# Routing a mixture-of-experts layer from the raw residual, and picking expert 0's rows on the chip

## The chip, the cores and the metric

The kernel runs on one core of one Trainium2 chip. The metric is the device time of one launch in microseconds (us); lower is better. Before the change three runs took 1797.56, 1800.13 and 1800.36 us (median 1800.13).

## The reference

One inference step of a two-layer decoder, all in float32: 256 prompt tokens and 32 sample tokens (8 sequences of 4), 288 tokens in all, with 1024 channels. Layer 0 is a convolution module and a dense SwiGLU, layer 1 is sparse attention over a paged cache and a mixture of experts (MoE). The change lies between the attention's output projection and the first expert:

```python
def rmsnorm(x, g):
    y = x32 * lax.rsqrt(jnp.mean(x32 * x32, axis=-1, keepdims=True) + EPS)
    return (y * g.astype(jnp.float32)).astype(x.dtype)

# layer 1, after attention: o @ w_out is added to the stream h
xn = rmsnorm(h, norm_ffn[1])
h = h + moe_ffn(xn, ...)

def moe_ffn(x, w_router, wg, wu, wd):
    logits = (xf @ w_router).astype(jnp.float32)          # 288 x 8
    top_v, top_i = lax.top_k(logits, 2)
    top_w = jax.nn.softmax(top_v, axis=-1)
    for e in range(8):                                     # 1024 -> 2816 -> 1024 each
        out = out + combine[:, e:e + 1] * swiglu(xf, wg[e], wu[e], wd[e])
```

Each token goes to two of eight experts. RMSNorm multiplies a token's row by one positive number (one over its root mean square) and each channel by a gain; the first doesn't change which two logits of a token are the largest.

## The kernel before

The program is written engine by engine, with an instruction stream for each of TensorE (PE), VectorE (DVE), ScalarE (ACT), GpSimd (POOL) and SyncE (SP). Each stream runs in the order in which it is written, and the streams meet at named semaphores. Nothing is reordered by a scheduler. Tokens lie in three tiles of 128, 128 and 32. The stream h is held transposed (`hT`: 128 channels of each of 8 chunks on the partitions, 288 tokens in the free dimension).

The work around the change, in order:

1. Output projection (`START["wout"]`, four slots of 256 output channels, matmuls recorded under `linear`, L1565). After each slot DVE adds the result to `hT` (L1390). The PE's count `slot_used` after each slot also frees that slot of the weight ring for SP.
2. RMSNorm number 3 (`norm(3, sqM)`): DVE squares (L1110), PE sums over channels with a matrix of ones (L1534), ACT takes the root (L732), DVE inverts it (L1102) and scales the eight chunks into `xnT` (L1105).
3. Router: 24 matmuls with 8 columns give the logits in token rows (L2003). DVE ranks each token's logits and marks the two largest in `mk8` (L1399 to L1410). PE counts, with a triangular matrix `before`, how many earlier tokens chose each expert (L2019, L2022). From that DVE works out for every token the two rows of a DRAM scratch, `xg_scratch`, to which its normalized row goes (`ridI`, ready at L1448), the order of the other seven experts by load, and a flag that says whether some expert got more rows than its capacity (`CAPS`, 96 for expert 0).
4. Meanwhile PE turns `xnT` (L2009) and `hT` (L2032) into token rows; ACT copies them out as `Xn` and `hN`.
5. POOL scatters `Xn` to `xg_scratch` in six indirect DMAs (L711). When all six have landed, ACT's queue reads the 128 rows of expert 0 back (`next_rows(0)`, L1005), PE transposes them (`rows_in`, L2038), ACT copies them out as `XeT` (L1002), and PE starts expert 0 (`fewer`, L2119). ACT at once asks for the next expert's rows (`next_rows(1)`).
6. Every expert streams 33 weight slots of 1 MB through a ring of 11 slots that SP fills in order (`expert_slots`, L616). The first 11 slots of expert 0 are asked for during and after step 1; slot 11 and those behind it wait until the PE has used up earlier ones (`gu_mm`): slot 11 waits for the end of the first two of expert 0's eleven column groups.
7. If the flag is set, all engines run two more rounds over the eight experts. At the end POOL gathers the results (L717), and DVE and ACT add, normalize and store them.

## Time and profile before

| what | value |
|---|---|
| median of three runs | 1800.13 us |
| profiled execution, its own time | 1797.2 us |
| its span | 1795.5 us |
| PE busy | 1648.5 us (92%) |
| DVE / ACT / POOL busy | 385.3 (21%) / 278.9 (16%) / 137.9 us (8%) |
| DMA, mean over the span | 268 GB/s |
| last output projection matmul ends | 954.25 us |
| first matmul of expert 0 starts | 1000.55 us |

The times of the trace run from the start of the span. The profiled execution took 1.7 us more than its span, and lies 2.9 us under the median of the runs. A busy share over the whole span says little here, because the stages have different limits: in the stretch between the last two rows of the table no engine is busy throughout.

### The profile page before, as it was taken

The numbers are of one execution on the slowest core, as the hardware profiler recorded it, in microseconds if no ns is written. First come the engines' busy times: TensorE is split into PE (matmuls) and PEld (weight loads), VectorE is DVE, ScalarE is ACT, GpSimd is POOL, SyncE is SP. The second block draws the span as 40 slices with busy tenths as digits, with TensorE's granted clock in tenths as the row PEclk, the third lists the DMA queues.
The fourth block names the chain that finished last, engine by engine and source line by source line (L and its number), as shares of the span: only waits on it lengthen the run. The fifth ranks groups of instructions, "written<-read, shape, count | busy, mean of one in ns | idle before, by whom it ended". The sixth has DMA issues, their size and how long they took to land.

```text
span 1795.5 us, 43071 instructions
## 1 busy us (share of the span) xinstructions
PE 1648.5 (92%) x19124; PEld 1208.8 (67%) x19124; DVE 385.3 (21%) x842; ACT 278.9 (16%) x610; POOL 137.9 (8%) x198
## 2 busy tenths in 40 slices
PE   7989999799999899998987799889997999999982
PEld 5789997577777778666666455479554569845541
DVE  2999011200000301665514000000000000001002
ACT  2310001100000011555412110100010100001011
POOL 0272000300000001122200000000000000000001
PEclk9999999899999999999998899999998999999997
DMA  9666656594475461669865599998999998889995
GB/s 262 169 191 190 190 190 213 181 359 131 139 300 180 133 154 66 271 218 295 281 160 214 210 367 390 393 382 291 382 353 400 384 396 318 338 307 357 394 390 196
DMA packets 275149, 481.76 MB, mean 268 GB/s; under 512 B 33072, under 2 KB 149690, under 8 KB 274584
## 3 DMA queue, kind: packets, MB, share of 16 engines
q1 hardware_dynamic: 245216, 396.72, 64.0%
q0 software_dynamic: 13120, 45.15, 7.3%
q10 hardware_dynamic: 16632, 37.15, 5.5%
q8 instruction: 152, 2.49, 0.6%
q14 instruction: 29, 0.24, 0.0%
HBM read 446.33 MB, written 40.98 MB: 271 GB/s over the span
## 4 chain that ended last, share of the span: by engine, by line
PE 49%; issue 44%; ACT 3%; DVE 2%; ACTq 1%; DMA 1%; POOL 0%; POOLq 0%; DVEq 0%
PE ps L1565 17%; PE ps L1624 9%; PE ps L1719 5%; PE ps L1741 2%; PE ps L1906 2%; PE ps L1764 2%; PE ps L1825 1%; PE ps L1917 1%; PE ps L1973 1%; PE ps L1821 1%; PE ps L1534 1%; ACT arena L967 1%; PE ps L1856 1%; PE ps L1838 1%; ACT arena L976 1%
## 5 line engine op out<-in xcount | busy, mean ns | idle before, releaser
L1565 PE MATMUL ps<-arena 128*128 128x288 f32 x1216 | 304.1, 414 | 1.8 <-ACT arena L837 1.1
L1565 PEld LDWEIGHTS ps<-arena 128*128 128x128 f32 x1216 | 235.2, 194 | 68.4 <-ACT arena L837 1.5
L2119 PE MATMUL ps<-arena 128*32 128x256 f32 x4224 | 249.4, 388 | 21.1 <-DMA arena<-in_moe_w_up 20.0
L2119 PEld LDWEIGHTS ps<-arena 128*32 128x32 f32 x4224 | 136.4, 111 | 114.6 <-issue 31.8
L2066 PE MATMUL ps<-arena 128*128 128x128 f32 x1408 | 159.2, 276 | 6.4 <-DMA arena<-in_moe_w_gate 6.4
L1624 PE MATMUL ps<-arena 64*64 64x128 f32 x4096 | 160.1, 311 | 5.1 <-issue 5.0
L2066 PEld LDWEIGHTS ps<-arena 128*128 128x128 f32 x1408 | 158.8, 193 | 7.3 <-issue 7.3
L1624 PEld LDWEIGHTS ps<-arena 64*64 64x64 f32 x4096 | 155.4, 249 | 9.5 <-issue 8.8
L2153 PE MATMUL ps<-arena 128*32 128x256 f32 x2640 | 149.1, 380 | 12.7 <-DMA arena<-in_moe_w_down 12.7
L1482 DVE TENSOR_TENSOR arena<-arena,ps 64x256 f32<-64x256 f32 (+2 forms) x66 | 32.5, 492 | 501.7 <-ACT arena L1040 501.7
L2153 PEld LDWEIGHTS ps<-arena 128*32 128x32 f32 x2640 | 82.7, 109 | 74.7 <-DMA arena<-in_moe_w_down 19.0
L1148 DVE SCALAR_TENSOR_TENSOR arena<-arena 128x256 f32<-128x256 f32 x240 | 120.2, 587 | 0.0
L1719 PE MATMUL ps<-arena 128*128 128x288 f32 x352 | 85.7, 405 | 1.5 <-DVE arena L1188 1.5
L518 POOL DMA_DIRECT2D arena<-in_cache_kv x64 | 45.2, 712 | 469.1 <-PE ps L1797 351.8
L1719 PEld LDWEIGHTS ps<-arena 128*128 128x128 f32 x352 | 66.4, 189 | 20.9 <-DVE arena L1188 2.0
L2076 PE MATMUL ps<-arena 128*128 128x512 f32 x176 | 76.1, 592 | 0.2
L717 POOL DMA_INDIRECT arena<-yg_scratch,arena x6 | 5.5, 921 | 782.5 <-ACTq L1069 781.0
L2076 PEld LDWEIGHTS ps<-arena 128*128 128x128 f32 x176 | 33.2, 189 | 41.9 <-issue 41.9
L1033 ACT ACTIVATE arena<-ps 128x128 f32<-128x128 f32 (+2 forms) x66 | 20.1, 304 | 232.6 <-PE ps L2096 232.6
L1472 DVE TENSOR_TENSOR arena<-arena,ps 128x256 f32<-128x256 f32 x22 | 9.3, 421 | 212.8 <-ACT arena L1018 212.8
L2138 PE MATMUL ps<-arena 128*32 128x256 f32 x960 | 54.9, 380 | 0.0
L963 ACT ACTIVATE arena<-ps 128x1024 f32<-128x1024 f32 x40 | 38.8, 1022 | 50.7 <-PE ps L1906 50.7
(348 smaller groups left out, 1359.1 us busy)
## 6 DMA issues: line engine op xcount, KB each, us to landing
arena<-in_moe_w_gate SPq DMA_DIRECT2D x88, 1024.0 KB, 13.8
arena<-in_moe_w_up SPq DMA_DIRECT2D x88, 1024.0 KB, 12.5
arena<-in_moe_w_down SPq DMA_DIRECT2D x88, 1024.0 KB, 12.2
arena<-in_cache_kv SPq DMA_DIRECT2D x176, 256.0 KB, 5.7
arena<-in_cache_kv POOLq DMA_DIRECT2D x80, 256.0 KB, 7.3
xg_scratch<-arena POOLq DMA_DIRECT2D x26, 512.0 KB, 17.6
arena<-in_conv_w_pw SPq DMA_DIRECT2D x12, 1024.0 KB, 13.1
arena<-in_ffn_w_gate SPq DMA_DIRECT2D x11, 1024.0 KB, 11.9
```

The source lines that it names most:

```text
L518: eng.dma_start(dst, src).then_inc(sem(key_sem(pr, u)), 16)
L963: sc.activation(view(key_slot(g // 10, g % 10), 2, 512), ps[:, bk:bk + 2, :], ACT.Copy)\
L1148: ins = v.scalar_tensor_tensor(out=o, in0=f, scalar=tap, in1=o, op0=ALU.mult, op1=ALU.add)
L1565: ins = mm(dst, w[:, k, c * P:(c + 1) * P], rhs[:, k, :], start=(k == 0), stop=(k == KD - 1))
L1624: ins = mm(ps[64 * kvi:64 * kvi + 64, 2 * (b % 2) + r, 0:P], x[rows, kvi, :, d], w1d[rows, kvi, (d + 32 * r) % HD, :], start=(d == 0), sto ...
L1719: ins = mm(ps[:, c, 0:T], w[:, kk, c * P:(c + 1) * P], Hf[:, 2 * k + kk, :], start=(k == 0 and kk == 0), stop=(k == 10 and kk == 1))
L1741: mm(ps[0:n, bk + t, 0:KVC], xnT[:, k, t0:t0 + n], w[:, k, :], start=(k == 0), stop=(k == KD - 1))
L2066: ins = mm(dst, w[k][:, c * P:(c + 1) * P], XeT[:, k, :], start=(k == 0), stop=(k == KD - 1))
L2076: ins = mm(ps[:, 4 + c, :], He[:, 2 * k + kk, :], w[:, kk, 512 * c:512 * (c + 1)], start=(k == 0 and kk == 0), stop=(k == 10 and kk == 1))
L2119: ins = mm(ps[quarter(j), bk, 0:2 * P], XeT[:, k, quarter(g)], pair[m][k], start=(k == 0), stop=(k == KD - 1), skip_group_check=True)
L2138: ins = mm(ps[quarter(j), bk, 2 * P:4 * P], XeT[:, k, quarter(2)], (held, pair)[r][m][k], start=(k == 0), stop=(k == KD - 1), skip_group_c ...
L2153: ins = mm(ps[quarter(j), 4 + g, 0:256], rows(g, k, kk), w[:, kk, 256 * j:256 * (j + 1)], start=(k == 0 and kk == 0), stop=(k == 10 and kk ...
```

## The change

The router no longer waits for the norm. Its weights are multiplied by the gain `norm_ffn` once, far ahead (DVE), and the logits are made from `hT` itself: the first half of the router's matmuls and of the transposes of `hT` into token rows are put between the third and the fourth slot of the output projection, the other half behind it. Each token's factor, one over its root mean square (`rcol`), now comes from the token rows: ACT squares them with a sum along the row, in two halves. It is applied later, in the softmax's exponent, in the rows that are scattered, and for expert 0 in the selection below. The whole of `norm(3)` in the transposed layout is gone, as are the transposes of `xnT`.

Expert 0's rows no longer go through DRAM. For each token its place in expert 0 (`at0`, or -1) is compared with a row of column numbers, which gives a 0/1 matrix scaled by `rcol` (`chosen`, tokens by 96 places). PE multiplies `chosen` (as the weight) with the token rows `hN` (streamed, 512 columns at a time), ACT copies the 96 rows out to `Ye`, PE transposes them, and DVE multiplies by the gain on the way to `XeT`. The scatter remains for the other experts. Its rows are now made by DVE (`hN` times `rcol` times a broadcast of the gain, `gainF`), after `XeT`. ACT asks for the second expert's rows in the middle of expert 0, at its group 5, and no longer ahead of it.

```diff
@@ POOL
-            gp.wait_ge(sem("wout_done"), 1)
-            gain = a["norm_final"]
-            gp.dma_start(gam, ...)
+            gp.wait_ge(sem("o_mm"), PAIRS)
+            for dst, gain in ((gainF, a["norm_ffn"][1]), (gam, a["norm_final"])):
+                gp.dma_start(dst, ...).then_inc(sem("gam_in"), 16)
@@ ACT
-            act.wait_ge(sem("wout_done"), 1)
-            norm(3)
-            for t, (t0, n) in enumerate(TILES):
-                act.wait_ge(sem("xr_mm"), t + 1)
-                sc.activation(Xn[0:n, t, :], ps[0:n, bk:bk + 2, :]..., ACT.Copy).then_inc(sem("xr_ev"), 1)
+            sc.activation(small[:, 7:8], ident[:, 0:1], ACT.Sqrt)
+            for half in range(2):
+                for t, (t0, n) in enumerate(TILES):
+                    act.wait_ge(sem("hn_mm"), 3 * half + t + 1)
+                    rows, cols = ps[0:n, (1, 4)[half] + t, :], slice(512 * half, 512 * half + 512)
+                    sc.activation(hN[0:n, t, cols], rows, ACT.Copy).then_inc(sem("hn_ev"), 1)
+                    sc.activation(Xn[0:n, t, cols], rows, ACT.Square, accum_out=halfsq[0:n, t, half:half + 1])\
+                      .then_inc(sem("hn_sq"), 1)
+            act.wait_ge(sem("norm_sq"), KD + 5)
+            sc.activation(rcol, ssq, ACT.Sqrt, scale=1.0 / D, bias=eps).then_inc(sem("norm_root"), 1)
             act.wait_ge(sem("rt_max"), 1)
             for t, (t0, n) in enumerate(TILES):
-                ins = sc.activation(pe8[0:n, t, :], lg[0:n, t, :], ACT.Exp, bias=m8[0:n, t, 0:1])
+                ins = sc.activation(pe8[0:n, t, :], lg[0:n, t, :], ACT.Exp, bias=m8[0:n, t, 0:1], scale=rcol[0:n, t:t + 1])
             ins.then_inc(sem("rt_exp"), 1)
-            for t, (t0, n) in enumerate(TILES):
-                act.wait_ge(sem("hn_mm"), t + 1)
-                sc.activation(hN[0:n, t, :], ps[0:n, bk:bk + 2, :]..., ACT.Copy).then_inc(sem("hn_ev"), 1)
+            sc.activation(small[:, 7:8], ident[:, 0:1], ACT.Silu)
+            for half in range(2):
+                act.wait_ge(sem("hn_mm"), 7 + half)
+                sc.activation(Ye[0:C0, 512 * half:512 * half + 512], ps[0:C0, 4 + half, :], ACT.Copy).then_inc(sem("hn_ev"), 1)
...
-            act.wait_ge(sem("xg_out"), 6 * 16)
-            next_rows(0)
-            rows_in(1)
-            next_rows(1)
...
+                    if n == 0 and u == 5:
+                        act.wait_ge(sem("xg_out"), 6 * 16)
+                        next_rows(1)
@@ DVE
+            v.tensor_tensor(wr, wr, vec[:, FFN1:FFN1 + KD].unsqueeze(2).to_broadcast([P, KD, NE]), ALU.mult)
...
-            ins.then_inc(sem("wout_done"), 1)
-            dve.wait_ge(sem("wout_done"), 1)
-            norm(3, sqM)
+            v.memset(Hs[0:64], 0.0)
...
             count = ps[:, 0, 24:32]
+            link(v.scalar_tensor_tensor(out=at0, in0=pfx[:, :, 0], scalar=1.0, in1=mk8[:, :, 0], op0=ALU.add, op1=ALU.mult))
+            link(v.tensor_scalar(at0, at0, -1.0, None, ALU.add))
+            dve.wait_ge(sem("hn_sq"), 6)
+            v.tensor_tensor(ssq, halfsq[:, :, 0], halfsq[:, :, 1], ALU.add).then_inc(sem("norm_sq"), 1)
+            dve.wait_ge(sem("norm_root"), 4)
+            link(v.reciprocal(rcol, rcol))
+            for t, n in tiles:
+                ins = v.tensor_scalar(chosen[0:n, t, :], ps[0:n, 7, 0:C0], at0[0:n, t:t + 1], rcol[0:n, t:t + 1],
+                                      ALU.is_equal, ALU.mult)
+            ins.then_inc(sem("norm_out"), 1)
+            v.tensor_tensor(m8[:, :, 0:1], m8[:, :, 0:1], rcol.unsqueeze(2), ALU.mult).then_inc(sem("rt_max"), 1)
...
             v.tensor_copy(ridI, rid.rearrange("p t j -> p (t j)")).then_inc(sem("rid_ready"), 1)
+            dve.wait_ge(sem("xt_mm"), 1)
+            turned = ps[:, 6:8, :].rearrange("p a (b c) -> p (a b) c", c=P)
+            v.tensor_tensor(XeT[:, :, 0:C0], turned[:, :, 0:C0],
+                            vec[:, FFN1:FFN1 + KD].unsqueeze(2).to_broadcast([P, KD, C0]), ALU.mult).then_inc(sem("xe_ev"), 1)
+            dve.wait_ge(sem("gam_in"), 32)
+            for t, n in tiles:
+                v.scalar_tensor_tensor(out=Xn[0:n, t, :], in0=hN[0:n, t, :], scalar=rcol[0:n, t:t + 1], in1=gainF[0:n, :],
+                                       op0=ALU.mult, op1=ALU.mult).then_inc(sem("xr_ev"), 1)
@@ PE
+            def route(k0, k1):
+                for k in range(k0, k1):
+                    if k % 2 == 0:
+                        pe.wait_ge(sem("norm_out"), NO + k // 2 + 1)
+                    for t, (t0, n) in enumerate(TILES):
+                        ins = mm(ps[0:n, 0, 8 * t:8 * t + 8], hT[:, k, t0:t0 + n], wr[:, k, :], ...)
+                return ins
+            def rows_turned(half):
+                for t, (t0, n) in enumerate(TILES):
+                    for c in range(4):
+                        ins = tr(ps[0:n, (1, 4)[half] + t, c * P:(c + 1) * P], hT[:, 4 * half + c, t0:t0 + n], ident)
+                    ins.then_inc(sem("hn_mm"), 1)
             for j in range(4):
+                if j == 3:
+                    route(0, 4)
+                    rows_turned(0)
...
-            pe.wait_ge(sem("wout_done"), 1)
-            norm(3, sqM)
...
+            route(4, KD).then_inc(sem("rt_mm"), 1)
             rows_turned(1)
+            mm(ps[:, 7, 0:P], ones, before, start=True, stop=True)
             pe.wait_ge(sem("mk_ready"), 1)
...
-            pe.wait_ge(sem("xr_ev"), 1)
-            rows_turned(2)
...
+            pe.wait_ge(sem("hn_ev"), 6)
+            pe.wait_ge(sem("norm_out"), NO + 5)
+            for half in range(2):
+                for t, (t0, n) in enumerate(TILES):
+                    ins = mm(ps[0:C0, 4 + half, :], chosen[0:n, t, :], hN[0:n, t, 512 * half:512 * half + 512],
+                             start=(t == 0), stop=(t == 2))
                 ins.then_inc(sem("hn_mm"), 1)
+            for c in range(KD):
+                if c % 4 == 0:
+                    pe.wait_ge(sem("hn_ev"), 7 + c // 4)
+                ins = tr(ps[:, 6 + c // 4, (c % 4) * P:(c % 4) * P + C0], Ye[0:C0, c * P:(c + 1) * P], ident[0:C0, 0:C0])
+            ins.then_inc(sem("xt_mm"), 1)
```

How the streams read before and after, at the places that matter. A row of these lists is a line of the program, the operation, what it writes and reads (`ps` is PSUM, `arena` SBUF), the shape of the result and a count. First PE before, from the output projection (L1565) over the norm's sums (L1534), the router (L2003), the transposes (L2009, L2032), the counts (L2019, L2022) and the transposes of the rows read back (L2038):

```order
L1565 MATMUL ps<-arena 128x288 x64
L1534 MATMUL ps<-arena 128x288 x8
L2003 MATMUL ps<-arena 128x8 x16
L2003 MATMUL ps<-arena 32x8 x8
L2009 MATMUL ps<-arena 128x128 x16
L2019 MATMUL ps<-arena 128x8 x3
L2019 MATMUL ps<-arena 32x8 x3
L2022 MATMUL ps<-arena 128x8 x3
L2009 MATMUL ps<-arena 32x128 x8
L2032 MATMUL ps<-arena 128x128 x16
L2032 MATMUL ps<-arena 32x128 x8
L2038 MATMUL ps<-arena 128x128 x8
```

PE after, from the last chunk of the router's second half (L2019) on: transposes (L2027), the row of column numbers (L2041), the counts (L2047, L2050), the selection (L2056), the transposes of the 96 rows (L2062), and expert 0 (L2147).

```order
L2019 MATMUL ps<-arena 128x8 x2
L2019 MATMUL ps<-arena 32x8
L2027 MATMUL ps<-arena 128x128 x8
L2027 MATMUL ps<-arena 32x128 x4
L2041 MATMUL ps<-arena 128x128
L2047 MATMUL ps<-arena 128x8 x3
L2047 MATMUL ps<-arena 32x8 x3
L2050 MATMUL ps<-arena 128x8 x3
L2056 MATMUL ps<-arena 96x512 x6
L2062 MATMUL ps<-arena 128x96 x8
L2147 MATMUL ps<-arena 32x256 x64
```

The eight sums are gone, half of the router and of the transposes (12 and 12) have moved ahead of the projection's last slot, 24 transposes are left out, and six wide matmuls stand where the read back was.

ACT before, from the root of the norm (L732) to the rows read back (L1005) and copied out (L1002), with the semaphores that each instruction waits for:

```order
L732 ACT_TABLE_LOAD [waits norm_sum]
L732 ACTIVATE arena<-ps,arena 128x288 [waits wout_done]
L987 ACTIVATE arena<-ps 128x1024 [waits xr_mm] x2
L987 ACTIVATE arena<-ps 32x1024 [waits xr_mm]
L991 ACT_TABLE_LOAD
L991 ACTIVATE arena<-arena 128x8 [waits rt_max]
L991 ACTIVATE arena<-arena 128x8
L991 ACTIVATE arena<-arena 32x8
L997 ACTIVATE arena<-ps 128x1024 [waits hn_mm] x2
L997 ACTIVATE arena<-ps 32x1024 [waits hn_mm]
L1005 DMA arena<-xg_scratch 128x1024 [waits xg_out]
L1002 ACTIVATE arena<-ps 128x1024 [waits xt_mm]
```

ACT after, from the last tile's copy (L993) and square (L994) over the root (L997), the exponents (L1000) and a one-element Silu (L1002) to the copy of the selected rows (L1005) and expert 0's first activation (L1042):

```order
L993 ACTIVATE arena<-ps 32x512 [waits hn_mm]
L994 ACTIVATE arena<-ps 32x512
L997 ACTIVATE arena<-arena 128x3 [waits norm_sq]
L1000 ACT_TABLE_LOAD
L1000 ACTIVATE arena<-arena 128x8 [waits rt_max]
L1000 ACTIVATE arena<-arena 128x8
L1000 ACTIVATE arena<-arena 32x8
L1002 ACT_TABLE_LOAD
L1002 ACTIVATE arena<-arena 128x1
L1005 ACTIVATE arena<-ps 96x512 [waits hn_mm] x2
L1042 ACTIVATE arena<-ps 64x256 [waits gu_ev,gu_mm]
```

Two table loads now stand between the root and the copy of the selected rows; the read back is gone from this place. It stands later, in the middle of expert 0, again on ACT (L1012 asks for the second expert's rows, L1042 and L1035 are expert 0's own activations and copies):

```order
L1035 ACTIVATE arena<-ps 128x128 [waits ht_mm]
L1042 ACTIVATE arena<-ps 64x512 [waits gu_ev,gu_mm]
L1012 DMA arena<-xg_scratch 128x1024 [waits xg_out]
L1035 ACTIVATE arena<-ps 128x256 [waits ht_mm]
L1042 ACTIVATE arena<-ps 64x256 [waits gu_ev,gu_mm]
```

Whatever ACT has to do for expert 0 behind that wait stands still until the scatter has landed.

## Rows read from the trace of the kernel before

**Rows 1.** Windows between projection and expert 0; columns are named in the first line
```profile
core 0: us, PE busy (x) PEld busy (x) DVE busy (x) ACT busy (x) POOL busy (x), PEclk, DMA share, GB/s
923.90:954.30 30.40, 30.34 (x123) 23.40 (x121) 2.29 (x4) 0.00 (x0) 0.00 (x0) 0.98 0.38 121
968.00:974.00 6.00, 6.00 (x41) 5.95 (x42) 0.84 (x7) 0.00 (x0) 0.00 (x0) 0.50 1.05 387
978.40:987.00 8.60, 6.35 (x32) 5.07 (x32) 6.98 (x37) 6.04 (x8) 1.84 (x2) 0.60 0.06 26
987.00:997.00 10.00, 0.00 (x0) 0.00 (x0) 0.00 (x0) 0.00 (x0) 3.86 (x5) 0.65 0.72 266
```
**Rows 2.** Chain of waits in order of time: start us, us, engine, line
```profile
921.24 33.01 PE ps L1565 x128
...
956.57 4.14 PE ps L1534 x16
...
962.61 1.97 DVE arena L1102
...
977.54 0.87 PE ps L2022 x6
```
**Rows 3.** Timeline, 893 to 1014 us: start, duration, engine, line, operation, shapes
```profile
893.86 1.97 PE L1906 MATMUL ps<-arena 128*128 128x128 f32 x16
...
909.05 2.50 ACT L976 ACTIVATE arena<-ps 128x512 f32<-128x512 f32 x5
...
954.27 0.75 DVE L1390 TENSOR_TENSOR arena<-arena,ps 128x576 f32<-128x576 f32 x1 [7.00 <-PE ps L1565]
...
965.17 7.96 PE L2003 MATMUL ps<-arena 128*128 128x8 f32 x48 [4.47 <-DVE arena L1105]
...
973.07 3.52 PE L2009 MATMUL ps<-arena 128*128 128x128 f32 x16
973.24 0.17 DVE L1399 COPY arena<-ps 128x16 f32<-128x16 f32 x1 [5.09 <-PE ps L2003]
...
975.58 0.18 DVE L1410 TENSOR_SCALAR arena<-arena 128x24 f32<-128x24 f32 x1
...
976.43 1.11 PE L2019 MATMUL ps<-arena 128*128 128x8 f32 x12
...
978.77 0.17 DVE L1419 SCALAR_TENSOR_TENSOR arena<-ps,arena 128x8 f32<-128x8 f32 x1
...
980.44 1.28 ACT L991 ACT_TABLE_LOAD   x1
...
981.73 0.68 ACT L991 ACTIVATE arena<-arena 128x8 f32<-128x8 f32 x3
...
982.77 0.17 DVE L1448 CAST arena<-arena 128x6 int32<-128x6 f32 x1
...
985.69 0.91 DVE L1475 MEMSET arena<- 64x1024 f32 x1 [0.15 <-issue]
...
991.23 0.85 POOL L711 DMA_INDIRECT xg_scratch<-arena  x1 [0.30 <-issue]
994.20 0.35 ACTq L1005 DMA_DIRECT2D arena<-xg_scratch  x1
...
1000.55 8.60 PE L2119 MATMUL ps<-arena 128*32 128x256 f32 x128 [1.11 <-ACT arena L1002]
...
1013.27 0.37 SPq L616 DMA_DIRECT2D arena<-in_moe_w_up  x1
```
**Rows 4.** The page's costliest groups: line, operation, shapes, count, busy, mean ns
```profile
L2076 PE MATMUL ps<-arena 128*128 128x512 f32 x176 | 76.1, 592 | 0.2
```
**Rows 5.** Windows in the experts, columns as in the first group
```profile
1000.60:1013.30 12.70, 12.70 (x202) 6.85 (x206) 0.42 (x1) 1.88 (x4) 0.00 (x0) 0.88 0.12 41
...
1100.00:1200.00 100.00, 83.20 (x1171) 53.49 (x1164) 5.52 (x13) 9.35 (x26) 0.00 (x0) 0.95 1.04 391
```
**Rows 6.** Groups by line and shape, 1000 to 1795 us: busy us, mean ns
```profile
L1501 DVE SCALAR_TENSOR_TENSOR arena<-arena 128x1024 f32<-128x1024 f32 x4 | 5.1, 1285 | 38.3 <-DMA arena<-yg_scratch,arena 38.3
```

More of the change, by code:

```diff
@@ L341, in build @@
         ssq = take(3)
+        halfsq = take(3, 2)
+        rcol = take(3)
+        at0 = take(3)
         rkA = take(3, NE, NE)
@@ L344, in build @@
         HT = He.rearrange("p a b -> p (a b)")
+        C0 = CAPS[0]
+        chosen = HT[:, 0:3 * C0].rearrange("p (t c) -> p t c", t=3)
+        gainF = XeN
+        NO = 3 * KD
         key8 = take(NE)
@@ L1065, in _ @@
                 act.wait_ge(sem("y_put"), YPUT[NE] + 2 * NE * 48)
[L1066 removed]
+                act.wait_ge(sem("xe_in"), (3 * NE + 1) * 16)
             act.wait_ge(sem("y_put"), YPUT[NE])
[L1068 removed]
+            act.wait_ge(sem("xe_in"), (NE + 1) * 16)
             act.sem_inc(sem("y_all"), 1)
@@ L1389, in _ @@
                 dve.wait_ge(slot_used, START["wout"] + j + 1)
-                ins = v.tensor_tensor(hT[:, 2 * j:2 * j + 2, :], hT[:, 2 * j:2 * j + 2, :], ps[:, 2 * j:2 * j + 2, 0:T],
-                                      ALU.add)
-            ins.then_inc(sem("wout_done"), 1)
-            dve.wait_ge(sem("wout_done"), 1)
-            norm(3, sqM)
+                if j == 1:
+                    v.memset(halfsq, 0.0)
+                v.tensor_tensor(hT[:, 2 * j:2 * j + 2, :], hT[:, 2 * j:2 * j + 2, :], ps[:, 2 * j:2 * j + 2, 0:T],
+                                ALU.add).then_inc(sem("norm_out"), 1)
+            v.memset(Hs[0:64], 0.0)
             link(v.memset(lg, 0.0))
@@ L1474, in experts @@
                      .then_inc(sem("gu_ev"), 1)
-            link(v.memset(Hs[0:64], 0.0))
             def fewer(n, turn, ng):
@@ L1990, in _ @@
             pe.wait_ge(sem("ot_ev"), PAIRS)
+            def route(k0, k1):
[3 more added lines that the diff above has]
+                    for t, (t0, n) in enumerate(TILES):
+                        ins = mm(ps[0:n, 0, 8 * t:8 * t + 8], hT[:, k, t0:t0 + n], wr[:, k, :], start=(k == 0 and t == 0),
+                                 stop=(k == KD - 1), skip_group_check=True)
+                return ins
[4 more added lines that the diff above has]
+                    ins.then_inc(sem("hn_mm"), 1)
             for j in range(4):
+                if j == 3:
+                    route(0, 4)
+                    rows_turned(0)
                 w = slot(START["wout"] + j).rearrange("p (k n) -> p k n", k=KD)
@@ L1996, in _ @@
                 ins.then_inc(slot_used, 1 if j < 3 else 1 + M0 - NPRE)
-            pe.wait_ge(sem("wout_done"), 1)
-            norm(3, sqM)
-            for t, (t0, n) in enumerate(TILES):
-                for k in range(KD):
-                    operand(k)
-                    ins = mm(ps[0:n, 4, 8 * t:8 * t + 8], xnT[:, k, t0:t0 + n], wr[:, k, :], start=(k == 0),
-                             stop=(k == KD - 1))
-            ins.then_inc(sem("rt_mm"), 1)
-            def rows_turned(t):
-                t0, n = TILES[t]
-                for c in range(KD):
-                    ins = tr(ps[0:n, 2 * (t % 2) + c // 4, (c % 4) * P:(c % 4 + 1) * P], xnT[:, c, t0:t0 + n], ident)
-                ins.then_inc(sem("xr_mm"), 1)
-            rows_turned(0)
+            route(4, KD).then_inc(sem("rt_mm"), 1)
             rows_turned(1)
+            mm(ps[:, 7, 0:P], ones, before, start=True, stop=True)
             pe.wait_ge(sem("mk_ready"), 1)
@@ L2018, in _ @@
                     lhs = before[0:n, 0:n] if s == t else ones[0:m, 0:n]
[L2019 removed]
+                    mm(ps[0:n, 0, 8 * t:8 * t + 8], lhs, mk8[0:m, s, :], start=(s == 0), stop=(s == t))
             for s in range(3):
                 m = TILES[s][1]
[L2022 removed]
+                ins = mm(ps[:, 0, 24:32], ones[0:m, :], mk8[0:m, s, :], start=(s == 0), stop=(s == 2))
             ins.then_inc(sem("pfx_mm"), 1)
[L2024 to L2033 removed]
+            pe.wait_ge(sem("hn_ev"), 6)
[4 more added lines that the diff above has]
+                             start=(t == 0), stop=(t == 2))
+                ins.then_inc(sem("hn_mm"), 1)
+            for c in range(KD):
[3 more added lines that the diff above has]
+            ins.then_inc(sem("xt_mm"), 1)
             def rows_in(n):
[L2036 removed]
+                pe.wait_ge(sem("xe_in"), (n - 1) * 16)
                 for c in range(KD):
```

36 lines of the change are left out of this document (8 added, 28 removed).

## The prediction

> **What bounds the kernel now.** I read the windows first, because a share over the whole span mixes stages. In the output projection PE is busy for 30.34 of 30.40 us. Between it and the experts nothing is: from 978.4 to 987 PE works 6.35 of 8.6 us at a granted clock of 0.60, the transfers stand at 0.06 of their time, and from 987 to 997 no engine computes at all [rows 1]. The chain of waits then gives the order. The last projection matmul ends at 954.25 (921.24 + 33.01); norm, router, ranking and counting follow one after the other until 978.41 (977.54 + 0.87) [rows 2]. The timeline gives the rest: `ridI` at 982.94 (982.77 + 0.17), the last scatter issued at 992.08, the read back asked for at 994.20, the first matmul of expert 0 at 1000.55 [rows 3]. So 46.3 us lie between projection and expert 0, and all of them are on the path.
>
> What bounds the stage behind it decides whether an earlier start reaches the end. From 1100 to 1200 the transfers are at 1.04 and 391 GB/s while PE has work for 83.2 of 100 us [rows 5]: the weight stream leads there. But that stream stands still in the gap, since all 11 slots are full, and SP asks for the next slot at 1013.27, 12.7 us after expert 0 starts [rows 3]; from 1000.6 to 1013.3 the transfers are at 0.12 [rows 5]. That request waits for PE to finish two column groups. PE and stream are therefore released by the same event, and whatever moves expert 0 forward moves both.
>
> **The change, step by step.** I follow the path from 954.25 with the durations of this execution and put the start of expert 0, S, together.
>
> *Inserted into the projection:* 12 router matmuls and 12 transposes. The router took 7.96 us for 48, so 12 take 2.0; 16 transposes took 3.52, so 12 take at most 2.6 [rows 3]. Both were at a clock of 0.50 for the most part from 968 to 974 [rows 1]; 16 such transposes in the attention stage took 1.97, about half [rows 3]. The projection ran at 0.98 [rows 1], so I take half of 4.6: 2.3 us, and keep 4.6 as the other end. The projection ends at 956.55. Nothing waits there: the adds of slots 0 and 1 are long done.
>
> *Add, memset, router:* DVE adds the last slot (0.75) and now clears `Hs` (0.91 as measured at L1475) before it may read the logits [rows 3]; the second half of the router, 2.0 us at most and half of it beside the add, ends no later. The logits are read at 958.5 instead of 973.24. The removed norm (sums 4.14, root, a reciprocal of 1.97, eight scalings [rows 2]) needs no replacement here.
>
> *Ranking and counting:* unchanged. Ranking runs from 973.24 to 975.76, 2.52 us; counting from 976.43 to 978.41, 1.98 [rows 2, 3]. The second half of the transposes runs beside the ranking. That gives 961.0 and, with 0.1 for the handover, 963.1. At half clock 18 matmuls at the router's pace (7.96 / 48) would take 3.0, one us more.
>
> *Factor and selection matrix (new, DVE and ACT):* two copies take 0.36 as before (978.41 to 978.77); the 20 small dependent operations behind L1419 took 4.17 us, 0.21 each, and four are added (0.84) [rows 2, 3]. The root counts as one of the three exponents and a little, 0.3 [rows 3]. The three comparisons read 96 columns from PSUM: between 0.17 (an 8-column read) and 0.75 (576 columns) [rows 3], I take 0.3 each. Sum 2.4: 965.5. ACT's squares are done by then: copy 0.5 each [rows 3], square about 0.7, three pairs 3.7 us behind transposes that come out from 958.5 on.
>
> *Selection on PE (new):* six matmuls of 512 columns. 176 such took 76.1 us, 0.43 each at full clock [rows 4], so 2.6, or 5.2 at half. I take half clock, since in the gap before, the same sort of short work between waits was granted 0.50 and 0.60 [rows 1]: 970.7. A gain against these numbers is excluded, for the array has that many columns to stream; only the clock is open.
>
> *Copy, transposes, gain:* the second copy 0.5; four transposes 0.9 (0.22 each); DVE multiplies 768 elements per partition from PSUM, 0.75 x 768 / 576 = 1.0; handovers 0.2. S = 973.3. At full clock the sum would be 970.3, but DVE is still on the chain to `ridI` until 965.5 + 0.2 + 4.2 = 969.9, so 971.0.
>
> *The two table loads on ACT:* a load took 1.28 us and the exponent began 0.01 us after it [rows 3]. The first needs no semaphore and runs behind the root at 964.5, beside the comparisons; exponents 0.7, second load 1.3, the one-element Silu 0.2: ACT is free at 968.0, and the first half of the selection is out at 968.1. They cost nothing, by 0.1 us. The Silu load that stood at expert 0's start is only moved here.
> The Trainium skill says otherwise ("ScalarE: Activation LUTs", section "What ACT_TABLE_LOAD costs"): each switch of the table set costs a drain of about 1.38 us beside the 1.28 of the load. By that rule ACT would be free at about 970.7, the second copy would end 0.5 us later than in my sum (S = 973.8), and 2.2 us later in the sum at full clock. The trace shows no such drain on either side of the load at 980.44, and I go by the trace.
>
> *Behind the start of expert 0.* DVE makes the rows for the scatter: three at 1.285 [rows 6], then the rest of the chain, 2.7 us as between 982.94 and L1475 at 985.69 [rows 3]. It is free for expert 0's products at S + 6.6. The first is wanted at about S + 5.6, but PE needs its result only after the second column group, 8.6 us after the start [rows 3]; this hides it with 1.5 us to spare. POOL issues six scatters, 5.7 us busy (1.84 + 3.86) and 0.30 between two [rows 1, 3], landed 2.1 us after the last (992.08 to 994.20): S + 11.2. ACT asks for the second expert's rows at group 5, about S + 29, so its wait is over. Seven weight slots of the first eleven are asked for 2.3 us later than before; at 387 GB/s [rows 1] they take 19 us from 956.6 and are in before the groups that need them.
>
> *What is paid back:* the second expert's rows, 0.52 MB, were read while the transfers stood still and are now read in the middle of expert 0, in the stretch where the stream leads. At 391 GB/s that is 1.3 us; I count it in full, with 0 as the other end. The read of expert 0's own rows falls away, in a time when nothing else moved. Scaling the router's weights and the two broadcasts of gains lie in stages where DVE and POOL have room; I count nothing.
>
> **Sum.** 1000.55 - 973.3 = 27.2 us earlier, less 1.3: 26 us. Against the profiled execution's own 1797.2 that is 1771.2; against the median, 2.9 higher, 1774.1. I forecast the middle, 1773.
>
> **Rivals.**
> *Clock high throughout (faster still).* The rows hold both levels of the clock, 0.50 from 968 to 974 and 0.98 in the projection [rows 1]; if the selection finds the upper one and it stays, S = 971.0, and expert 0's first 12.7 us, granted 0.88 [rows 5], win up to 1.5. With the row read hidden the gain is 31 us: 1766 to 1769. Against it: PE waits before the selection as it did in the gap.
>
> *The transfers collide (smaller gain).* The scatter lands 1.5 us before the weight stream restarts at S + 12.7, where it had idle time before. If it lands late, its 2.4 MB (288 rows of 4 KB, twice) fall on the stream: 6 us at 391 GB/s [rows 5], so 1779. For it: 1.5 us is little, and the weights of the first eleven slots may still be landing when it begins; against it: POOL has from S + 1.3 to S + 12 for it, and before, it had landed 2.1 us after its last issue.
>
> *Nothing reaches the end.* If the stream led from the gap on, an earlier start would find no weights and the end would stay: 1797 to 1800. Against it: the shares of 0.06 and 0.12 [rows 1, 5]; the stream waits for PE there.
>
> *Slower: the routing itself shifts.* The logits are now summed from unscaled values with gained weights; they round differently. A token whose second and third logit are almost equal may go to another expert. If one expert is filled to its capacity, one more row sets the flag, and all engines run two more rounds of eight experts, each about as long as the present one (1000.55 to the end, some 790 us): 3300 us or more. It decides from the first row over a capacity. The profile shows that the flag is off now, and nothing of how full the experts are; near ties among 288 tokens are rare.
>
> **How the numbers follow.** Forecast 0.70 (its own range 1768 to 1778: S between 971.0 and 978, the latter with insertion and counting at half clock and 0.75 for each comparison, on the profiled execution's base and on the median's), high clock 0.12, collision 0.12, nothing 0.03, slower 0.03. The range of 1766 to 1782 holds the first three but for their edges. What a measurement can tell from no change is 0.2%, about 3.6 us; the first three cases are faster by more: 0.94; the same 0.03; slower 0.03.
>
> **What the new profile would show.** Right: the projection ends near 956.5; the logits are read near 958.5; the comparison ends near 965.5; six 512-column matmuls take 5 us (2.6 if the clock is up); expert 0 starts between 971 and 976; SP's request behind the eleventh slot comes 11 to 13 us later; windows of the experts look as before, moved by the same amount. Wrong: ACT waiting for a table load while the selection is out; DVE still on the scatter's rows when PE waits for expert 0's first product; a wait on ACT at group 5; an end that moved less than S by more than 3 us, which would mean that the stream lost what PE gained.

## The result, and the profile after

The changed kernel takes 1781.02 us (median of 4 runs, 1780.32 to 1785.01), the kernel before 1799.54 beside it (4 runs, 1797.56 to 1800.36): ratio 0.9903, interval 0.9886 to 0.9921. By this ratio that is about 17.5 us less, by the medians 18.5. The forecast had 26 us and 1773, with a range of its own of 1768 to 1778; the measured time lies above that range. Its profiled execution took 1781.64 us with a span of 1779.9, against 1797.2 and 1795.5.

The projection starts at another moment in each execution (919.3 to 928.0 us in the twelve profiles of this study), also between kernels whose code ahead of it is the same; what moves it was not looked into. So places are compared from the projection's start, W: 921.24 before, 922.17 after. S is the start of expert 0, R the moment at which SP asks for the weight slot behind the eleventh.

| | before | after | moved |
|---|---|---|---|
| projection ends, from W | 33.0 | 38.7 | 5.7 later |
| S, from W | 79.31 | 61.70 | 17.6 earlier |
| R, from W | 92.03 | 74.62 | 17.4 earlier |
| end of the span, from R | 782.2 | 783.1 | 0.9 later |

R comes 17.4 us earlier from W; less 0.9 for the later W and 0.9 for the longer stretch behind R, this gives the 15.6 us between the two spans. The chain of waits of the changed kernel (start us, us, engine, line) answers to [rows 2]:

```profile
922.17 25.24 PE ps L1587 x96
947.40 2.61 PE ps L2019 x24
950.01 2.75 PE ps L2027 x12
952.76 8.08 PE ps L1587 x32
960.85 2.60 PE ps L2019 x24
...
971.19 10.41 PE ps L2056 x12
```

Norm, root and reciprocal are gone from it. Two entries are new or larger than the forecast had them: the inserted router and transposes cost the projection 5.7 us, and the selection (L2056) takes 10.4. The timeline answers to [rows 3] (start, duration, engine, line, operation, shapes):

```profile
963.55 0.17 DVE L1405 COPY arena<-ps 128x16 f32<-128x16 f32 x1 [0.82 <-PE ps L2019]
...
968.69 0.18 DVE L1422 COPY arena<-ps 128x16 f32<-128x16 f32 x1 [2.46 <-PE ps L2050]
...
969.87 1.28 ACT L1000 ACT_TABLE_LOAD   x1
...
971.17 0.96 ACT L1000 ACTIVATE arena<-arena 128x8 f32<-128x8 f32 x3
971.19 10.40 PE L2056 MATMUL ps<-arena 128*96 128x512 f32 x12 [2.60 <-DVE arena L1432]
...
972.15 1.28 ACT L1002 ACT_TABLE_LOAD   x1
...
982.86 0.96 DVE L1468 TENSOR_TENSOR arena<-ps,arena 128x768 f32<-128x768 f32 x1 [7.66 <-PE ps L2062]
983.73 3.66 DVE L1472 SCALAR_TENSOR_TENSOR arena<-arena 128x1024 f32<-128x1024 f32 x3
983.87 8.80 PE L2147 MATMUL ps<-arena 128*32 128x256 f32 x128 [1.05 <-DVE arena L1468]
...
990.15 0.43 DVE L1505 TENSOR_TENSOR arena<-arena,ps 64x256 f32<-64x256 f32 x1
...
992.43 0.85 POOL L718 DMA_INDIRECT xg_scratch<-arena  x1 [0.30 <-issue]
...
996.79 0.37 SPq L623 DMA_DIRECT2D arena<-in_moe_w_up  x1
```

Logits are read at 963.55, counts at 968.69, the selection starts at 971.19 and expert 0 at 983.87. PE has waited 2.60 us for the comparisons when the selection begins. The windows (columns as in [rows 1]) show the clock of each stretch; the second and third lie in the work inserted between the slots, router and then transposes:

```profile
922.17:960.85 38.68, 38.68 (x167) 30.82 (x167) 2.25 (x4) 3.25 (x9) 0.00 (x0) 0.91 0.43 142
...
947.30:949.80 2.50, 2.50 (x24) 2.35 (x22) 0.75 (x1) 0.00 (x0) 0.00 (x0) 1.00 0.45 88
949.94:952.76 2.82, 2.82 (x15) 2.57 (x14) 0.00 (x0) 1.67 (x5) 0.00 (x0) 0.50 0.71 276
...
968.68:971.19 2.51, 0.00 (x1) 0.04 (x1) 1.99 (x11) 1.60 (x3) 0.00 (x0) 0.83 1.05 386
971.19:981.59 10.40, 10.40 (x13) 2.66 (x14) 3.46 (x20) 3.02 (x6) 0.00 (x0) 0.55 1.03 380
...
983.87:996.79 12.92, 12.92 (x202) 7.30 (x206) 6.27 (x17) 0.66 (x2) 5.82 (x6) 0.87 0.48 184
1100.00:1200.00 100.00, 84.66 (x1071) 61.41 (x1064) 4.66 (x11) 8.03 (x21) 0.00 (x0) 0.95 1.02 381
```

PE does nothing from 968.68 to 971.19, and then runs the selection at a granted clock of 0.55: the lower of its two levels (0.50) up to 980.59, and 1.00 for the last 1.0 us. The transfers stand at 1.03 beside it: the weights of expert 0 are still landing. Later, from 1100 to 1200, the experts look as before [rows 5].

The counts in two lists of one line's instructions (engine, operation, count: shortest, median and longest in ns, first and last start; shapes) turned out to matter. First the selection after, for which the code writes six matmuls (two halves of three token tiles, of which the third has 32 tokens); below it the same kernel's transposes L2027, for which the code writes 24 (eight chunks of three tiles).

```profile
L2056 PE MATMUL ps<-arena x12: 588/1061/1169, 971.2 to 981.0; 128*96 128x512 f32 x8, 32*96 32x512 f32 x4
```
```profile
L2027 PE MATMUL ps<-arena x24: 377/421/476, 949.9 to 965.7; 128*128 128x128 f32 x16, 128*32 128x128 f32 x8
```

Six written matmuls left 12 records, and each shape stands twice as often as it is written: here a float32 matmul is two records and a transpose is one. The forecast had divided by records and multiplied by written matmuls.

### The profile page after: what moved, and what is told of

Its sections match the earlier page's. It is cut to its first block, busy times and chain, and to the rows that moved or that the text cites. A ratio compares the mean times of both kernels' runs of the same rounds, so it can differ in the third digit from the quotient of the medians.

```text
span 1779.9 us, 43034 instructions
## 1 busy us (share of the span) xinstructions
PE 1647.1 (93%) x19098; PEld 1201.8 (68%) x19098; DVE 383.2 (22%) x845; ACT 280.2 (16%) x625; POOL 138.7 (8%) x199
## 4 chain that ended last, share of the span: by engine, by line
PE 50%; issue 44%; ACT 3%; DVE 2%; ACTq 1%; DMA 1%; POOL 0%; POOLq 0%; DVEq 0%
PE ps L1587 17%; PE ps L1646 9%; PE ps L1741 5%; PE ps L1763 2%; PE ps L1928 2%; PE ps L1786 2%; PE ps L1847 1%; PE ps L1939 1%; PE ps L1995 1%; PE ps L1843 1%; ACT arena L974 1%; PE ps L1878 1%; PE ps L1860 1%; PE ps L2056 1%; ACT arena L983 1%
## 5 line engine op out<-in xcount | busy, mean ns | idle before, releaser
L2147 PE MATMUL ps<-arena 128*32 128x256 f32 x4224 | 249.5, 388 | 19.6 <-DMA arena<-in_moe_w_up 18.6
L2147 PEld LDWEIGHTS ps<-arena 128*32 128x32 f32 x4224 | 136.3, 111 | 113.1 <-issue 30.1
L2106 PE MATMUL ps<-arena 128*128 128x512 f32 x176 | 76.1, 593 | 0.2
L1035 ACT ACTIVATE arena<-ps 128x128 f32<-128x128 f32 (+2 forms) x66 | 20.1, 305 | 231.4 <-PE ps L2124 231.4
## 6 DMA issues: line engine op xcount, KB each, us to landing
xg_scratch<-arena POOLq DMA_DIRECT2D x26, 512.0 KB, 17.6
```

The costliest lines, as they stand in the source:

```text
L2106: ins = mm(ps[:, 4 + c, :], He[:, 2 * k + kk, :], w[:, kk, 512 * c:512 * (c + 1)], start=(k == 0 and kk == 0), stop=(k == 10 and kk == 1))
L2147: ins = mm(ps[quarter(j), bk, 0:2 * P], XeT[:, k, quarter(g)], pair[m][k], start=(k == 0), stop=(k == KD - 1), skip_group_check=True)
```

## The experiments

Ratios are against runs of the kernel before on the same chip, 3 rounds each and 5 in the last two. The kernel before had medians of 1799.38 us (beside e1 to e4), 1802.59 (e5 to e8) and 1801.59 (e9 and e10). Columns from W in us; "sel." is the selection's time on PE.

| run | median us, ratio [interval] | sel. | S | R | end less R |
|---|---|---|---|---|---|
| changed kernel | 1781.02, 0.9903 [0.9886, 0.9921] | 10.40 | 61.70 | 74.62 | 783.1 |
| e1_direct | 1783.88, 0.9926 [0.9906, 0.9947] | 14.17 | 63.90 | 77.51 | 783.3 |
| e2_fill | 1775.89, 0.9872 [0.9854, 0.9891] | 5.87 | 59.96 | 71.19 | 782.8 |
| e3_routing_only | 1790.79, 0.9959 [0.9941, 0.9978] | none | 72.78 | 85.36 | 781.4 |
| e4_twice | 1784.84, 0.9931 [0.9912, 0.9950] | 16.16 | 67.37 | 78.60 | 781.9 |
| e5_small_fill | 1775.72, 0.9867 [0.9831, 0.9903] | 5.87 | 57.06 | 68.29 | 784.2 |
| e6_behind | 1783.70, 0.9904 [0.9868, 0.9941] | 10.34 | 61.62 | 74.54 | 783.2 |
| e7_spread | 1781.15, 0.9898 [0.9860, 0.9936] | 10.13 | 62.30 | 75.07 | 781.6 |
| e8_spread_fill | 1780.53, 0.9891 [0.9857, 0.9925] | 6.68 | 58.89 | 71.57 | 782.6 |
| e9_changed_again | 1781.13, 0.9885 [0.9862, 0.9908] | 10.42 | 61.78 | 74.70 | 781.7 |
| e10_small_fill_again | 1777.17, 0.9865 [0.9843, 0.9886] | 6.75 | 59.13 | 71.83 | 782.8 |

**Which part brings what: e3.** Only the routing part of the change; expert 0's rows go through the scratch as before, with scatter, read back and transposes, and the second expert's rows are again read ahead of expert 0. On PE the selection and its transposes are replaced by the old `rows_in`:

```diff
@@ PE
-            pe.wait_ge(sem("norm_out"), NO + 5)
-            for half in range(2):
-                for t, (t0, n) in enumerate(TILES):
-                    ins = mm(ps[0:C0, 4 + half, :], chosen[0:n, t, :], hN[0:n, t, ...], ...)
...
+            rows_in(1, 6)
@@ ACT
+            act.wait_ge(sem("xg_out"), 6 * 16)
+            next_rows(0)
...
```

> Edit: one part of the change alone. The router on the raw residual stays; expert 0's rows go through DRAM again (scatter of all rows, read back, eight transposes, copy), as before the change. Theory A: the selection path (10.4 + 2.3 us) stands against factor, three rows on DVE, six scatters, landing, read back, transposes and copy, some 20 us: S about 991.5, 7.6 us later than with the selection, 1788 to 1789, so that routing from the raw residual is worth some 10 of the 17 us and the selection some 7.6. Rival B (the selection at half clock is worth nothing against the round trip, all of the gain is the routing): S 984, 1781.

Routing alone moves S by 6.5 us (79.31 to 72.78), the selection by another 11.1. Some 10 and 7.6 had been expected; the routing's share is smaller. Part of it is lost because the earlier scatter runs into the weight stream. Timeline of e3:

```profile
989.40 0.85 POOL L718 DMA_INDIRECT xg_scratch<-arena  x1 [0.30 <-issue]
994.20 0.35 ACTq L1009 DMA_DIRECT2D arena<-xg_scratch  x1
997.71 1.94 PE L2046 MATMUL ps<-arena 128*128 128x128 f32 x8 [22.29 <-DMA arena<-xg_scratch]
...
1000.77 3.50 PE L2126 MATMUL ps<-arena 128*32 128x256 f32 x36 [1.11 <-ACT arena L1006]
```

The last scatter's issue ends at 990.25 and the read back is asked for at 994.20: 3.95 us, against 2.1 before [rows 3]. The window over the issues shows transfers at their limit, where the kernel before had 0.72 from 987 to 997 [rows 1]. Of the 2.95 MB moved in it, 1.74 came through the queue that carries the weights; the kernel before moved nothing through that queue while it issued its scatters (984 to 992.08).

```profile
982.90:990.25 7.35, 0.00 (x0) 0.00 (x0) 3.78 (x15) 0.00 (x0) 5.83 (x6) 0.50 1.04 401
```

So 8.6 us won up to the last issue (W + 70.8 to W + 62.3) become 6.7 at the landing. With the selection expert 0 no longer waits for that landing.

**Does the end follow, and what does a selection cost: e4.** The selection is done twice, the second time into the same places.

```diff
+            for turn in range(2):
                 for half in range(2):
...
-                ins.then_inc(sem("hn_mm"), 1)
+                    if turn:
+                        ins.then_inc(sem("hn_mm"), 1)
```

> Edit: the six selection matmuls are run twice, the second time over the first's result. Theory A: 12 more records; the clock rises about 980.6 as it did, so the second six run at full clock, 5.2 us; S 989.1 and the end 5.2 us later, 1786. If the clock stays at 0.50 it is 10.4 us and 1791. Rival C (the weight stream sets the end, so that S no longer counts one to one): S moves by 5 to 10 us and the end by less than half of that, 1781 to 1784.

Twelve written matmuls left 24 records and took 16.16 us. Windows of e4 over the first and the second six:

```profile
968.24:978.60 10.36, 10.36 (x13) 2.62 (x14) 3.45 (x20) 2.43 (x5) 0.00 (x0) 0.55 1.04 383
978.70:984.30 5.60, 5.60 (x12) 1.41 (x11) 0.00 (x0) 0.59 (x1) 0.00 (x0) 1.00 0.02 8
```

The same six cost 10.4 us at a clock of 0.55 and 16.16 - 10.4 = 5.8 at 1.00: 1.73 and 0.96 us for a written matmul. Counted at full clock the first six come to about the same, 10.4 x 0.55 = 5.7. S moves by 5.7, R by 4.0, since expert 0's first 128 records then take 7.11 us instead of 8.80. From R to the end is 781.9, against 783.1 in the changed kernel and 781.7 in e9, the same kernel once more. So 2.7 or 4.0 us reach the end, by which of the two e4 is compared with (the medians are 3.8 us apart), and this pair alone does not exclude that less than half of S's 5.7 us arrives. The whole table does: R lies between 68.3 and 92.0 us behind W, and what follows it takes 781.4 to 784.2 in every kernel.

**The clock alone: e2 and e5.** A few matmuls whose result nothing reads fill PE's 2.5 us wait ahead of the comparisons: 512, 512 and 256 columns in e2, without the second 512 in e5.

```diff
+            pe.wait_ge(sem("hn_sq"), 3)
+            for n in (512, 256):
+                mm(ps[:, 1, 0:n], ident, hT.rearrange("p a b -> p (a b)")[:, 0:n], start=True, stop=True)
             pe.wait_ge(sem("hn_ev"), 6)
             pe.wait_ge(sem("norm_out"), NO + 5)
```

> Edit: while PE waits for the selection matrix (2.5 us) it multiplies the identity with columns of hT into an unused bank (two matmuls of 512 columns and one of 256). The result is not used. Theory A: the granted clock, which is 0.83 in that wait and falls to 0.50 at its end, stays up; the selection takes 5.2 to 6.5 us instead of 10.4, S is 4 to 5 us earlier, 1776 to 1777. Rival B: the selection takes 10.4 us as before whatever the wait holds, 1781 or a little more. If the clock falls all the same, theory A isn't tested, and the fill costs nothing.

> Edit: as in the fill before, but less of it (one matmul of 512 columns and one of 256, three records: 1.3 us at full clock, 2.6 at half, against a wait of 2.5). Theory A (the selection costs 5.2 us more because the clock is at its lower level; dense work in the wait keeps or brings back the upper one): the selection takes 5.5 to 7 us and starts no later than without the fill; projection start to first matmul of expert 0 about 57 us instead of 61.7 in the change, 1776. Rival B' (the larger fill helped only because its own 4.6 us of work came ahead of the selection, so the clock comes up a fixed while after the transposes and the small fill just moves less): the selection takes 9 to 10.4 us, 61 us, 1780.

Timeline and then windows of e5:

```profile
967.04 1.56 PE L2054 MATMUL ps<-arena 128*128 128x512 f32 x4
...
969.71 5.87 PE L2059 MATMUL ps<-arena 128*96 128x512 f32 x12 [1.11 <-DVE arena L1432]
...
977.86 7.11 PE L2150 MATMUL ps<-arena 128*32 128x256 f32 x128 [1.05 <-DVE arena L1468]
...
989.09 0.37 SPq L623 DMA_DIRECT2D arena<-in_moe_w_up  x1
```
```profile
967.04:969.71 2.67, 1.56 (x6) 0.71 (x5) 1.99 (x11) 1.59 (x3) 0.00 (x0) 1.00 1.05 387
969.71:975.58 5.87, 5.87 (x13) 1.66 (x14) 3.46 (x20) 3.03 (x6) 0.00 (x0) 1.00 1.05 385
...
977.86:989.09 11.23, 11.23 (x202) 6.59 (x206) 6.28 (x17) 0.66 (x2) 5.82 (x6) 1.00 0.78 290
```

Nothing is left out here and one thing added, and the selection drops from 10.40 to 5.87 us; the clock is 1.00 from the filler to R. S comes 4.6 us earlier than in the changed kernel and R 6.3. In e2 the filler itself ran at 0.50 and took 4.63 us, so that it outlasted the wait by some 2 us; the selection behind it took 5.87 as well. By their medians e2 and e5 are some 5 us faster than the changed kernel, with more work on PE; but those are other groups of runs, and the intervals of the ratios overlap. The places in the traces are the firmer evidence: in the four profiles with a filler (e2, e5, e8, e10) the selection takes 5.87 to 6.75 us, in the four without (the changed kernel, e6, e7, e9) 10.13 to 10.42.

**Another way to select: e1.** The token rows as weight, the one-hot matrix streamed, so that the result comes out transposed and the turn falls away.

```diff
-                    ins = mm(ps[0:C0, 4 + half, :], chosen[0:n, t, :], hN[0:n, t, 512 * half:512 * half + 512], ...)
+            for c in range(KD):
+                for t, (t0, n) in enumerate(TILES):
+                    ins = mm(ps[:, 6 + c // 4, ...], hN[0:n, t, c * P:(c + 1) * P], chosen[0:n, t, :], ...)
```

> Edit: expert 0's rows are selected with the token rows as weight and the one-hot matrix streamed (24 written matmuls of 96 columns), so that the transposed rows come out at once; the copy to Ye and the eight transposes fall away. Theory A (the selection of the change is dear because every written float32 matmul is two records and because the granted clock is 0.50 there): 48 records at 0.22 us at half clock, 10.6 us, about as long as the 10.4 of the change, but the copy, the transposes and half of the gain step behind it go: S about 1.2 us earlier, 1780. Rival B (not the clock but the operands are slow: the one-hot weight, or rows that ACT has just written): with weight and stream exchanged the time per record would be another, 5.3 us or less in all, S 6 us earlier, 1775.

A miss: 24 written matmuls, 48 records, 14.17 us, 0.295 a record where 0.22 had been expected. DVE's step with the gain is done in two halves here. Group of that line in e1, and the window over it:

```profile
L2056 PE MATMUL ps<-arena x48: 416/421/528, 968.4 to 982.2; 128*128 128x96 f32 x32, 32*128 32x96 f32 x16
```
```profile
968.40:982.57 14.17, 14.17 (x48) 11.36 (x48) 4.01 (x21) 2.43 (x5) 0.00 (x0) 0.50 0.77 284
```

The clock was 0.50 throughout. S comes 2.2 us later than in the changed kernel, where the turn costs 2.28 in all but the selection ends at the upper clock. Which form is better at one and the same clock is not settled by this. An estimate for the upper level: 14.17 x 0.50 = 7.1 and the 0.65 behind it make 7.7 us, against e5's 5.87 + 2.28 = 8.15 with the turn. The direct form with a filler was not run. Rival B, slow operands, is out: e4 and e5 use the operands of the change and take 5.8 to 5.9 us at 1.00.

**Where the inserted work stands: e6 and e7.** In e6 all of the router and the transposes stand behind the projection; in e7 they are cut into pieces of two chunks or one tile among the slots' matmuls.

```diff
                 if j == 3:
-                    route(0, 4)
-                    rows_turned(0)
...
-            route(4, KD).then_inc(sem("rt_mm"), 1)
+            route(0, KD).then_inc(sem("rt_mm"), 1)
+            rows_turned(0)
```

> Edit: the half of the router and of the transposes that the change puts between the third and fourth slot of the projection is put behind the fourth. Theory A (PE's work lies on the path wherever it stands; the place buys only that ACT's copies and squares of the first half run beside the projection, and costs a stretch at the lower clock in the fourth slot): router and transposes 11 us behind the projection, the squares later by some 3 us: projection start to expert 0 about 63 to 66 us, against 61.7; the projection itself 33.0 us again instead of 38.7; 1783 to 1786. Rival D (the place in the projection is what costs: it lowers the clock for all that follows): the selection at full clock, 57 us, 1776.

```diff
-                if j == 3:
-                    route(0, 4)
-                    rows_turned(0)
+                if j >= 2:
+                    route(2 * j - 4, 2 * j - 2)
...
+                    if j == 3:
+                        rows_turned(0, c)
...
```

> Edit: the router's matmuls and the transposes are spread in small pieces over the projection's third and fourth slot (chunks 0 to 5 of the router, the first half of the transposes and most of chunks 4 and 5), so that only chunks 6 and 7 stay behind the projection; the clearing of Hs moves ahead of the last add. Theory A: short pieces between full matmuls leave the clock at its upper level through the projection: 24 + 24 router records and 24 transposes cost 8 us in all instead of 11.6, and 2.5 to 3.5 us less stand behind the projection: projection start to expert 0 about 58 to 59 us if the selection stays at half clock, 1778. Rival D: as many pieces, as many drops of the clock; nothing won, 61.7, 1781.

e6, timeline:

```profile
957.65 5.89 PE L2019 MATMUL ps<-arena 128*128 128x8 f32 x48
963.47 5.38 PE L2027 MATMUL ps<-arena 128*128 128x128 f32 x24
...
973.81 10.34 PE L2054 MATMUL ps<-arena 128*96 128x512 f32 x12 [2.60 <-DVE arena L1432]
```

The insertion is worth nothing: 61.62 against 61.70, where 63 to 66 had been expected, or 57 by the rival. What stands between the slots costs the same there as behind them. e7 was meant to spare the dip of the clock in the projection and did so; it gave nothing on the path. The logits are read at W + 41.3, against 41.4 in the changed kernel: PE waits 0.84 us for the last add before the two chunks that are left. Behind that the clock is at its lower level while PE counts, and the counts come at W + 47.4 instead of 46.5. Windows of e7, the projection and what follows the ranking:

```profile
922.13:961.00 38.87, 38.86 (x180) 30.79 (x180) 3.09 (x5) 3.38 (x9) 0.00 (x0) 0.96 0.44 142
...
964.00:967.00 3.00, 2.23 (x11) 1.81 (x10) 1.88 (x12) 2.95 (x9) 0.00 (x0) 0.50 1.06 408
967.00:971.00 4.00, 2.41 (x14) 2.22 (x14) 0.98 (x7) 0.60 (x2) 0.00 (x0) 0.50 1.05 386
```

**Both together: e8.** The pieces of e7 with the filler of e5.

> Edit: the spread router and the small fill together. Theory A: the two gains add, 58.5 less 4.5: about 54 us from projection start to expert 0, 1773 to 1774. Rival B' or D: no more than one of the two gains, 57 to 61 us, 1776 to 1780.

A miss too: the filler took 2.93 us and the selection 6.68, so S is at 58.89, no better than the filler alone. The gains don't add.

**Once more, side by side: e9 and e10.** The changed kernel and e5 unchanged, on one chip.

> The changed kernel once more, beside the small fill on the same chip. Theory (the fill's gain is the selection at full clock, 4 to 6 us on the path): the changed kernel's selection takes 10.1 to 10.5 us behind the projection, expert 0 starts 61 to 63 us after the projection's start, and its ratio is 0.9895 to 0.991. Rival (the two differ only by how far upstream stages happen to run): both kernels come out alike, within 0.001 of each other.

> The small fill (512 and 256 columns in TensorE's wait) once more. Theory: selection 5.8 to 6 us, expert 0 starts 57 to 58.5 us after the projection's start, SP's request 68 to 70 us after it, and the ratio lies 0.002 to 0.0035 under that of the changed kernel beside it (4 to 6 us). Rival (upstream scatter alone made it look better): ratio 0.9895 to 0.991, like the changed kernel. If the clock does not come up behind the projection this time, the start is at 60 and the gain 2 us.

The small fill is ahead again, 1777.17 against 1781.13, by 0.002 in the ratio; the intervals overlap, so by the times alone the two are not told apart in these runs. By the path they are: R lies at 71.83 against 74.70. This time the fill won 2.6 us in S, not 4.6, so that S at 59.13 misses the expected 57 to 58.5. Windows of e10, counting and filler, then the selection in two pieces:

```profile
964.00:971.80 7.80, 7.80 (x31) 5.82 (x30) 3.66 (x23) 4.66 (x12) 0.00 (x0) 0.50 1.05 394
971.80:973.60 1.80, 1.80 (x4) 0.66 (x4) 1.59 (x10) 1.78 (x4) 0.00 (x0) 0.50 1.04 385
973.60:978.48 4.88, 4.88 (x11) 1.20 (x9) 1.85 (x11) 1.20 (x3) 0.00 (x0) 1.00 1.05 388
```

The clock is 0.50 up to 973.60, 1.8 us into the selection, where e5 with the same program has 1.00 from the filler on.

## Why the prediction was right and wrong

The direction, the path and the level of the clock were right; the failed step is the price of PE's float32 matmuls. The forecast's path from the old end of the projection to S, against the changed kernel's:

| step | forecast us | measured us | difference |
|---|---|---|---|
| inserted into the projection | 2.3 | 5.7 | +3.4 |
| its end to the logits read | 1.95 | 2.70 | +0.75 |
| ranking | 2.5 | 2.52 | 0 |
| counting and handover | 2.1 | 2.62 | +0.5 |
| factor and selection matrix | 2.4 | 2.50 | +0.1 |
| selection on PE | 5.2 | 10.40 | +5.2 |
| copy, transposes, gain | 2.6 | 2.28 | -0.3 |
| sum | 19.05 | 28.7 | +9.65 |

- **Selection on PE: wrong, by a factor of two.** The step took "six matmuls of 512 columns. 176 such took 76.1 us, 0.43 each" from [rows 4]. The 176 are records; the loop behind that line (11 pairs of rows by two by two, twice) writes 88 matmuls, so one is 0.865 at full clock. At half that gives 6 x 1.73 = 10.4, and 10.4 was measured. That the two agree so closely is luck: at full clock the six took 5.8 to 5.9 (e4, e5), 0.96 to 0.98 each and not 0.865, and the last 1.0 us of the 10.4 ran at the upper level. The warning stood in plain view: a router of 24 matmuls beside a row of x48 [rows 3]. The step called only the clock open; the row's own unit was open too.
- **Insertion: wrong, the same mistake and two more.** "7.96 for 48, so 12 take 2.0" halves the router: 12 written are 24 records. Nor did the upper clock halve their time: at the row's pace, mostly at 0.50, 24 records take 3.98 us, and at 1.00 they took 2.77. For the transposes the count was right, but the clock fell to 0.50 during the inserted work, and 12 took 2.82 where half of 2.6 had been taken. Together 5.6. The step from the projection's end to the logits holds the other half of the router, 2.77 again.
- **Counting: short by 0.5.** The step added 1.98 and 0.1 to the ranking's end, but in its own rows 0.67 us lie between that end (975.76) and the first count (976.43). Measured were 2.62 from the one to the reading of the counts, where the kernel before took 2.74.
- **Half clock for the selection: right.** PE waited 2.5 us and then ran at 0.50 for most of the 10.4 us; e5 changed only what PE does in that wait and the selection fell to 5.87.
- **Factor, comparisons, copy and turn, ranking: right** within 0.3 us each; all of them come from DVE and ACT rows or from transposes, where one instruction is one record.
- **Table loads cost nothing: right.** Loads at 969.87 and 972.15 took 1.28 us each; ACT is free at 973.65 and first needed at 976.87. The Trainium skill ("ScalarE: Activation LUTs", "What ACT_TABLE_LOAD costs") adds about 1.38 us of drain to each; here the next activation starts 0.02 us behind each load, so no drain shows in this trace either. The load also starts within 0.02 us of the end of the activation ahead of it. The prediction's 2.2 us for that rule in the sum at full clock doesn't follow from its terms: ACT free at 970.7, two copies and the 2.1 us behind them give 973.8, and that is 2.8 over 971.0.
- **Behind S: right.** DVE's products come at 990.15, ahead of PE's need; ACT doesn't wait at group 5; the end keeps its distance from R, 781.4 to 784.2 us in all eleven profiles of changed kernels, 782.2 before. The payback of 1.3 us (0.9 measured) is smaller than this scatter, and is neither confirmed nor refuted.
- **The rivals.** High clock throughout did not happen by itself; e5 produced it, and S then stands 24.1 us behind the old end of the projection (57.06 - 33.0), where that rival had 16.75. Insertion and selection account for 3.3 us each of the 7.3 us between them. The collision of scatter and stream did not happen in the changed kernel (0.48 of the transfers between S and R) but does in e3; that this rival's 1779 lies nearest to the measured time is a coincidence. That nothing reaches the end is refuted by the change itself (R 17.4 us earlier, the span 15.6 shorter), and the overflow of an expert did not come about: the span has no further rounds.

What stays open is when the clock comes back: e5 and e10 run one program, and the clock is up at W + 46.2 at the latest in the one and at W + 51.9 in the other. In e2 and e8, whose fillers also ran at 0.50, it is up at W + 51.9 and W + 51.6, and S came 1.7 and 3.4 us earlier than without the filler (e8 against e7); so e5's 4.6 is the best of four. That a filler helps is shown; how much it gives in one execution is not settled.

## What to carry to other kernels

Before a duration per instruction is taken from a group of records, compare the group's count with the loop that writes it, shape by shape; where it is twice the written count, the price of one written matmul is twice the record's. Ask also at which clock a burst will run, and price it at both levels: in this kernel the burst behind a wait of 2.6 us ran mostly at the lower one, and 1.6 to 2.9 us of useless matmuls in the wait bought 2.6 to 4.6 us in S. A price at one level, halved or doubled, nearly held for the wide matmuls of the selection and not for the router's narrow ones. And work inserted between busy stretches cost as much here as the same work behind them (e6).

## What the runs showed that had not been expected

- The same six-matmul burst cost 10.4 us at a clock of 0.55 and 5.8 to 5.9 us at 1.00, and in e4 both stand one behind the other in one program.
- The direct form of the selection lost: 48 records of 96 columns, 14.17 + 0.65 us (e1), against 12 records of 512 columns and a turn, 10.40 + 2.28. But the clock was 0.50 in the one and 0.55 in the other; at the upper level the two are estimated to lie within half a microsecond.
- A scatter issued while weights still landed took 3.95 us from its last issue to the read back instead of 2.1 (e3).
- The projection's start differs by up to 8.7 us between executions whose code ahead of it is the same, which is half of the whole effect; only places counted from W could be compared.
